# Sliding means of a pooling mixer: shifted adds replaced by products with band constants on TensorE

## The diff under test

For each chunk TensorE now transposes the four 128 x 128 blocks of the normed chunk into a PSUM bank, ScalarE copies the bank to SBUF, and TensorE multiplies each transposed block, in fp32, with a constant 128 x 128 band matrix that holds mean minus identity; a narrow second product of 1, 3, 7 or 15 columns carries the window over from the block before. The band constants (128 x 1088 floats) come by one DMA in place of the reciprocal counts. ScalarE makes the high part straight from PSUM, VectorE the low part. All of this runs by chunks, interleaved with the norm's chunks, where the old form ran by groups behind them. The group products and the order of their weight pieces stay; the banks of their outputs change.

```diff
-        POOL_H, POOL_W, POOL_R, POOL_P = 0, 8, 24, 28
-        POOL_Y = bank[4:6] + bank[0:4] + bank[6:8]
+        POOL_H, POOL_T, POOL_BAND = 0, 8, 24
+        POOL_Y = bank[4:8] + bank[4:8]
...
-        def window_sums(eng, link, g):
...
-            def pool_windows():
...
             def pool_mixer():
-                act.dma_start(wk(POOL_R, 4).rearrange("p (g t) -> p g t", g=4), A["window_rc"].partition_broadcast(P)) \
-                    .then_inc(rc_loaded, 16)
+                act.dma_start(wk(POOL_BAND, 3)[:, 0:4 * (2 * P + 16)], A["pool_band"]).then_inc(band_loaded, 16)
+                base = (n.norm - 1) * DC
+
+                def turned(k):
+                    act.wait_ge(h_turned, k + 1)
+                    nc.scalar.activation(wk(POOL_T + k), bank[k % 2][:], ACT.Copy).then_inc(h_turned_copied, 1)
+
+                def high(k):
+                    act.wait_ge(pooled, k + 1)
+                    nc.scalar.activation(chunk(h_hi, k), bank[2 + k % 2][:], ACT.Copy).then_inc(pooled_hi_ready, 1)
                 for k in range(DC):
-                    e = (n.norm - 1) * DC + k
-                    act.wait_ge(t_ready, e + 1)
+                    act.wait_ge(t_ready, base + k + 1)
                     nc.scalar.activation(wk(POOL_H + k), chunk(sg, k % 2), ACT.Identity,
                                          bias=shift_of(1)[:, k:k + 1]).then_inc(h_hi_ready, 1)
-                for g in range(4):
-                    act.wait_ge(pooled_ready, g + 1)
-                    nc.scalar.activation(chunk(h_hi, 2 * g, 2), wk(POOL_P + 2 * g, 2), ACT.Copy) \
-                        .then_inc(pooled_hi_ready, 1)
-                    if g >= 2:
-                        convert(g)
-                for g in range(4):
-                    if g >= 2:
-                        convert(g + 2)
-                    squares(2 * g)
-                    squares(2 * g + 1)
+                    if k >= 1:
+                        turned(k - 1)
+                    if k >= 2:
+                        high(k - 2)
+                    if k >= 6:
+                        convert(k - 4)
+                turned(DC - 1)
+                high(DC - 2)
+                high(DC - 1)
+                for d in range(DC):
+                    if d in (4, 6):
+                        convert(2 + d // 2)
+                    squares(d)
...
+            def pool_low(k):
+                dve.wait_ge(pooled_hi_ready, k + 1)
+                nc.vector.tensor_tensor(chunk(h_lo, k), bank[2 + k % 2][:], chunk(h_hi, k).bitcast(F32), ALU.subtract) \
+                    .then_inc(h_ready, 1)
...
             def pool_mixer(s):
...
+                def product(g):
+                    dve.wait_ge(unit_done, n.unit + g + 1)
+                    residual(2 * g, POOL_Y[2 * g][:])
+                    residual(2 * g + 1, POOL_Y[2 * g + 1][:])
+                convert(2)
                 coefficients(s)
...
+                product(0)
+                pool_low(5)
+                convert(3)
+                pool_low(6)
+                product(1)
+                pool_low(7)
+                product(2)
+                convert(4)
+                product(3)
+                convert(5)
                 n.unit += 4
...
             def pool_mixer():
-                for g in range(4):
-                    pe.wait_ge(h_ready, (n.norm - 1) * DC + 2 * g + 2)
+                base = (n.norm - 1) * DC
+
+                def turn(k):
+                    pe.wait_ge(h_hi_ready, base + k + 1)
+                    if k >= 2:
+                        pe.wait_ge(h_turned_copied, k - 1)
+                    for t in range(TB):
+                        ins = nc.tensor.transpose(bank[k % 2][:, t * P:(t + 1) * P],
+                                                  wk(POOL_H + k)[:, t * P:(t + 1) * P], ident)
+                    ins.then_inc(h_turned, 1)
+
+                def window(k):
+                    pe.wait_ge(h_turned_copied, k + 1)
+                    if k >= 2:
+                        pe.wait_ge(h_ready, base + k - 1)
+                    dst = bank[2 + k % 2]
+                    tail = 2 ** (k // 2 + 1) - 1
+                    for t in range(TB):
+                        block = wk(POOL_T + k)[:, t * P:(t + 1) * P]
+                        ins = nc.tensor.matmul(dst[:, t * P:(t + 1) * P], block, pool_band(k, t == 0), start=True,
+                                               stop=t == 0)
+                        if t:
+                            ins = nc.tensor.matmul(dst[:, t * P:t * P + tail], wk(POOL_T + k)[:, (t - 1) * P:t * P],
+                                                   pool_band(k, 2), start=False, stop=True)
+                    ins.then_inc(pooled, 1)
+
+                def group(g):
+                    pe.wait_ge(h_ready, base + 2 * g + 2)
                     for m in range(2):
-                        products(POOL_Y[2 * g + m][:], g, (2 * g, 2 * g + 1), h_hi, h_lo, True, True, cols=2 * P,
-                                 col=m * P, more=m == 0)
+                        d = 2 * g + m
+                        if d >= 4:
+                            pe.wait_ge(x_written, n.xchunk + d - 3)
+                        products(POOL_Y[d][:], g, (2 * g, 2 * g + 1), h_hi, h_lo, True, True, cols=2 * P, col=m * P,
+                                 more=m == 0)
+                pe.wait_ge(band_loaded, 16)
+                for k in range(DC):
+                    turn(k)
+                    if k:
+                        window(k - 1)
+                    if k >= 3 and k % 2:
+                        group((k - 3) // 2)
+                window(DC - 1)
+                group(3)
                 n.unit += 4
```

More of the change, by code:

```diff
@@ L213, in build @@
         z_ready = sem("z_ready")
-        win_ready = sem("win_ready")
-        rc_loaded = sem("rc_loaded")
-        pooled_ready = sem("pooled_ready")
+        band_loaded = sem("band_loaded")
+        h_turned = sem("h_turned")
+        h_turned_copied = sem("h_turned_copied")
+        pooled = sem("pooled")
         pooled_hi_ready = sem("pooled_hi_ready")
@@ L313, in rk, with pool_band @@
             return work_r[:, i * S:(i + 1) * S]
-        POOL_H, POOL_W, POOL_R, POOL_P = 0, 8, 24, 28
-        POOL_Y = bank[4:6] + bank[0:4] + bank[6:8]
+        POOL_H, POOL_T, POOL_BAND = 0, 8, 24
+        POOL_Y = bank[4:8] + bank[4:8]
+        def pool_band(k, part):
+            at_, width = POOL_BAND * S + k // 2 * (2 * P + 16) + part * P, P if part < 2 else 2 ** (k // 2 + 1) - 1
+            return work[:, at_:at_ + width]
         FOX_Q, FOX_QH, FOX_K, FOX_KH, FOX_V, FOX_P, FOX_F, FOX_CUM = 0, 2, 4, 6, 8, 10, 18, 19
@@ L750, in _ @@
                 elif step[0] == "pool":
-                    pool_windows()
                     add_squares()
@@ L1339, in low @@
                     if s == 1:
+                        if k >= 2:
+                            pool_low(k - 2)
                         return
@@ L1352, in norm @@
                         low(k - 1)
-                low(DC - 1)
+                if s != 1:
+                    low(DC - 1)
                 n.norm += 1
+            def pool_low(k):
+                dve.wait_ge(pooled_hi_ready, k + 1)
+                nc.vector.tensor_tensor(chunk(h_lo, k), bank[2 + k % 2][:], chunk(h_hi, k).bitcast(F32), ALU.subtract) \
+                    .then_inc(h_ready, 1)
             def coefficients(s):
@@ L1534, in pool_mixer @@
             def pool_mixer(s):
-                base = (n.norm - 1) * DC
+                def product(g):
[3 more added lines that the diff above has]
+                convert(2)
                 coefficients(s)
@@ L2200, in pool_mixer @@
             def pool_mixer():
-                for g in range(4):
-                    pe.wait_ge(h_ready, (n.norm - 1) * DC + 2 * g + 2)
-                    for m in range(2):
-                        products(POOL_Y[2 * g + m][:], g, (2 * g, 2 * g + 1), h_hi, h_lo, True, True, cols=2 * P,
-                                 col=m * P, more=m == 0)
+                base = (n.norm - 1) * DC
[7 more added lines that the diff above has]
+                    ins.then_inc(h_turned, 1)
@@ L2648, in constants @@
     seq = np.stack([np.cos(g), -np.sin(g)]).astype(np.float32)
-    rc = np.stack([1.0 / np.minimum(t + 1, w) for w in (2, 4, 8, 16)]).astype(np.float32)
+    bands = []
+    for w in (2, 4, 8, 16):
+        reach = (i[None] - i[:, None] >= 0) & (i[None] - i[:, None] < w)
+        bands += [reach / w - np.eye(P), reach / np.minimum(i + 1, w)[None] - np.eye(P),
+                  ((P + i[None] - i[:, None] < w) / w)[:, 0:16]]
     inv = (1.0 / (np.float32(10000.0) ** (np.arange(0, 32, 2, dtype=np.float32) / np.float32(32)))).astype(np.float32)
@@ L2658, in constants @@
              for h in (64, 32, 16, 8, 4, 2, 1)] + [i[:, None] == i[None]]
-    return {"consts": c, "dft_seq": seq, "window_rc": rc, "rope_m": rope_m.astype(np.float32),
```

(1 more changed line is left out.)

## What the kernel has to compute

```python
POOL_WINDOWS = (2, 4, 8, 16)

def pool_mixer(h, w_grp, scale):
    hf = h.astype(jnp.float32)
    cs = jnp.cumsum(hf, axis=1)
    cs_pad = jnp.pad(cs, ((0, 0), (POOL_MAX_W, 0), (0, 0)))
    pos = jnp.arange(s_)
    for gi, w in enumerate(POOL_WINDOWS):
        sl = slice(gi * POOL_GROUP, (gi + 1) * POOL_GROUP)
        prev = cs_pad[:, POOL_MAX_W - w:POOL_MAX_W - w + s_, sl]
        cnt = jnp.minimum(pos + 1, w).astype(jnp.float32)[None, :, None]
        outs.append((cs[..., sl] - prev) / cnt - hf[..., sl])
    pooled = jnp.stack(outs, axis=2)
    mixed = jnp.einsum('bsgc,gcd->bsgd', pooled, w_grp.astype(jnp.float32))
    ...
```

## Baseline

| | before |
|---|---|
| time, median of 3 | 3875.69 us (3874.26 to 3875.77) |
| the profiled execution's own time | 3875.1 us |
| its span | 3873.0 us |
| mean granted TensorE clock | 0.983 |
| PE busy | 3719.0 us (96%) |
| DVE busy | 1826.0 us (47%) |
| ACT busy | 1360.0 us (35%) |
| POOL busy | 255.7 us (7%) |
| DMA, mean over the span | 101 GB/s |

### Its profile

How to read it: one execution, slowest core, us unless ns; L and a number is a source line. 1 busy time by engine, 2 the same in 40 slices (tenths; PEclk the granted TensorE clock), 3 DMA queues, 4 the chain that set the end, 5 groups by cost and what they waited for, 6 DMA issues and landing times.

```text
span 3873.0 us, 44934 instructions
## 1 busy us (share of the span) xinstructions
PE 3719.0 (96%) x16592; PEld 2902.9 (75%) x16592; DVE 1826.0 (47%) x2405; ACT 1360.0 (35%) x2102; POOL 255.7 (7%) x154
## 2 busy tenths in 40 slices
PE   6999699999999999999999999999999999999999
PEld 5888478887887777888756677878875666787887
DVE  7743677424333555333354657443333555654332
ACT  3222332223323554232343434332234344433321
POOL 2000200000000000000010101200000010120000
PEclk8999899999999999999999999999999999999999
DMA  7843268433332221333312122333341122232332
GB/s 268 266 135 95 84 213 268 146 100 88 97 96 85 60 64 58 102 94 95 114 47 56 50 69 58 93 92 94 95 118 49 49 59 61 63 90 88 97 94 86
DMA packets 639945, 390.83 MB, mean 101 GB/s; under 512 B 17856, under 2 KB 601408, under 8 KB 638656
## 3 DMA queue, kind: packets, MB, share of 16 engines
q1 hardware_dynamic: 634432, 376.82, 32.9%
q10 hardware_dynamic: 5376, 12.14, 0.9%
HBM read 386.81 MB, written 2.10 MB: 100 GB/s over the span
## 4 chain that ended last, share of the span: by engine, by line
PE 90%; DVE 5%; issue 2%; ACT 1%; POOL 1%; DMA 0%; ACTq 0%; DVEq 0%; POOLq 0%
PE bank L1969 25%; PE bank L1971 24%; PE bank L1970 24%; PE bank L2150 2%; PE bank L2109 1%; PE bank L1984 1%; PE bank L1985 1%; PE bank L1986 1%; PE bank L2142 1%; PE bank L2252 1%; POOL ssum L716 1%; PE bank L2294 1%; PE bank L1995 1%; PE bank L2090 1%; PE bank L2133 1%
## 5 line engine op out<-in xcount | busy, mean ns | idle before, releaser
L1296 DVE TENSOR_TENSOR w_lo<-stage,w_hi 128x1024 fp32r<-128x1024 f32 x564 | 695.7, 1234 | 1432.9 <-ACT w_hi L779 1432.3
L1969 PE MATMUL bank<-h_hi,w_hi 128*128 128x512 f32 x3008 | 1199.9, 399 | 36.9 <-DVE h_lo L1543 27.0
L1971 PE MATMUL bank<-h_hi,w_lo 128*128 128x512 f32 x3008 | 1175.6, 391 | 0.0
L1970 PE MATMUL bank<-h_lo,w_hi 128*128 128x512 f32 x3008 | 1175.4, 391 | 0.0
L779 ACT ACTIVATE w_hi<-stage 128x1024 fp32r<-128x1024 f32 x564 | 596.7, 1058 | 1224.9 <-PE bank L1971 1212.9
L1969 PEld LDWEIGHTS bank<-h_hi,w_hi 128*128 128x128 f32 x3008 | 568.0, 189 | 176.5 <-DVE h_lo L1543 29.4
L1970 PEld LDWEIGHTS bank<-h_lo,w_hi 128*128 128x128 f32 x3008 | 568.0, 189 | 122.2 <-issue 8.0
L1971 PEld LDWEIGHTS bank<-h_hi,w_lo 128*128 128x128 f32 x3008 | 567.1, 189 | 120.3
L1971 PE MATMUL bank<-a_hi,w_lo 128*128 128x512 f32 x1056 | 410.9, 389 | 0.0
L1969 PE MATMUL bank<-a_hi,w_hi 128*128 128x512 f32 x1056 | 410.9, 389 | 0.0
L1970 PE MATMUL bank<-a_lo,w_hi 128*128 128x512 f32 x1056 | 410.9, 389 | 0.0
(11 more groups left out here) (259 smaller groups left out, 3693.9 us busy)
## 6 DMA issues: line engine op xcount, KB each, us to landing
stage<-in_ffn_w_in SPq DMA_DIRECT2D x176, 512.0 KB, 3.8
stage<-in_w_in SPq DMA_DIRECT2D x108, 512.0 KB, 3.8
stage<-in_w_gate_up SPq DMA_DIRECT2D x88, 512.0 KB, 3.7
ada_stage<-in_ada_w SPq DMA_DIRECT2D x128, 256.0 KB, 3.9
work<-in_ada_w SPq DMA_DIRECT2D x128, 256.0 KB, 5.5
stage<-in_ffn_w_out SPq DMA_DIRECT2D x64, 512.0 KB, 3.5
stage<-in_w_down SPq DMA_DIRECT2D x32, 512.0 KB, 3.7
stage<-in_ffn_w_out SPq DMA_DIRECT2D x32, 384.0 KB, 3.1
```

The costliest lines, as they stand in the source:

```text
L1296: nc.vector.tensor_tensor(lo, stage[:, slot * WORDS:(slot + 1) * WORDS], hi.bitcast(F32), ALU.subtract).then_inc(w_lo_ready, 1)
L1969: nc.tensor.matmul(dst, wh, chunk(hi, k), start=first and a == 0, stop=False)
L1970: nc.tensor.matmul(dst, wh, chunk(lo, k), start=False, stop=False)
L1971: ins = nc.tensor.matmul(dst, wl, chunk(hi, k), start=False, stop=last and a == len(ks) - 1)
```

## Expected

It took TensorE's list as the pooling stage's new path: GpSimd's sum at about 467.5 instead of 476.37 saves 9 us at full clock, less 2 us for the clock, net 7 us: 3868.7 us, 80% range 3860 to 3879.

## Timing with the edit

Run time stayed within half a per cent, down by 0.41%.

The changed kernel takes 3859.38 us, the median of six runs (3857.73 to 3864.09); the kernel before, beside it, 3875.82 us (3874.26 to 3877.55). The ratio is 0.9959, with a 95% interval of 0.9946 to 0.9972: 16.4 us less, and by the interval between 11 and 21 us. The profiled execution took 3862.64 us, so it is one of the longer ones.

The account below looks back on a forecast made before the run.

Parts of the forecast that it names:

- TensorE's list: Pooling stage: transposes, band and group products on TensorE become the path; GpSimd's sum starts about 467.5 instead of 476.37, 9 us saved.
- the clock: First transposes: TensorE falls to half clock about 3 us after going idle; 2 us taken off the saving.
- What bounds the stage: Pooling stage: path through VectorE's sums, products and splits before the change, TensorE's work after it; net 7 us saved.
- The price of the transposes: Pooling stage: a chunk's transposes are eight records at 0.115 us each, 0.9 us.
- The band products: Pooling stage: eight records and six short ones per chunk, about 1.4 us; with transposes, eight chunks take 18.6 us.
- the group products: Pooling stage: 2.9 us each at full clock; three come ahead of the last window, 8.6 us.
- The waits between them: Pooling stage: gaps in which TensorE waits for ScalarE's copies add an estimated 2 us.
- The landing of the constants: Before the first transpose: band constants, issued at 432.90, land near 437 with DMA shared with weight loads.
- the way to the slow side: Pooling stage: half clock throughout, list some 27 us longer, partly hidden, ending near 3892 us; slower by over 0.2%: chance 0.13.
- VectorE's sums: Old pooling stage: VectorE's window sums lie on the path to GpSimd's sum of squares at 476.37; no separate size given.

## Review

### Why the prediction was wrong

I predicted 3868.7 us, 7 us less, with a range of 3860 to 3879. Measured: 3859.4 us, 16.4 us less, 0.6 us below the range. The direction and the mechanism held, the size did not. Of the 9.4 us between forecast and measurement, 4.9 are TensorE's list, priced too high; 2 are the clock, which I took off and which took nothing in the execution whose stage ran at full clock; and some 2.6 us are not explained by the stage at all, where I had put the rest of the program at no change.

- **What bounds the stage: right, and the main cause of the outcome.** I said that the path ran through VectorE's window sums, that the change would make TensorE's list the path, and that the gain would be the earlier start of the sum of squares. From the issue of the stage's constants to the start of that sum it took 43.5 us before and 32.7 us in the first profile after, 29.7 us in a second one: 10.8 to 13.8 of the 16.4 us. That shorter stage is the main cause of the gain. That the old path ran through VectorE is shown by a run of the old form without GpSimd's window sums: VectorE's records beside them became 6.9 us shorter in all, and so did the stage. That TensorE's list is the new path is shown by a run with every chunk transposed twice: two chunks and a group product went from 6.71 to 7.60 us, the kernel from 3859.7 to 3862.7 us.
- **The price of the transposes: this is the step that failed.** I read 0.115 us per record from a later stage, rightly, and then gave four transposes eight records, as an fp32 product shows two. A transpose shows one: four take 0.47 us, not 0.92. The row I read could have told it, as its twenty records are the twenty transposes of that stage's loop. Over eight chunks that is 3.6 us too much. The band products (1.4 us a chunk predicted, 1.48 measured) and the group products (2.9 us, measured 2.84 from 444.73 to 447.57) were near. The waits between them, which I put at 2 us, come to about 0.6, 1.4 less: TensorE's stretch from the first transpose to the last window took 24.7 us at full clock, and its parts add up to 15.6 + 8.5 = 24.1 us with 0.6 us over. I had 18.6 + 8.6 + 2 = 29.2 us. These 4.5 us are nearly all of the 4.9 us by which the forecast for full clock missed the execution at full clock: the sum's start 34.6 us after the issue (467.5 less 432.9) against 29.7.
- **The landing of the constants: right.** Predicted near 437 us, 4.1 us after their issue; the first transpose started 3.7 and 3.8 us after it in the two profiles.
- **The clock: right in kind, off in how it acts.** I took off 2 us for half clock at the first transposes. One profile shows half clock for some 7 us, and it cost 3.0 us; another of the same kernel shows none. With TensorE kept busy until the constants were there, the stage took 29.6 us at full clock, but the kernel 3859.8 us, the same as without. So in these two profiles it is a toll of 0 and of 3.0 us, not a fixed one.
- **What I left out: the clock that a longer idle time costs.** As the way to the slow side I named half clock for the whole list, at 3892 us. A part of that is near, and starting the stage inside the norm keeps the kernel off it: its executions took 3857.6 to 3864.1 us. With the same band products behind the norm, TensorE idled 5.8 us, ran at 0.53 on the average from 441 to 458 us, and the kernel took 3874.8 us, hardly less than before the change; with fillers in that gap it took 3867.3 us. The stage took 40.6 us, 33.5 with fillers, and 29.7 with the overlap at full clock. In the fastest of its ten executions the same gap of 5.8 us brought only 6.8 us at half clock and a stage of 34.9 us. So the gain at the median needs both the shorter work and the overlap; how much of the overlap's 15.1 us is the clock is shown for the stage only (7.0 us, beside 3.8 us of longer path).
- **What the old form's 43.5 us were.** I took VectorE's sums as arithmetic. Without GpSimd's part of the sums the stage took 36.5 us: 6.9 us were VectorE slowed beside GpSimd, an add at 2.85 instead of 1.22 us. So the old form's stage falls into three steps on the way to the new one at full clock: 6.9 us slowing beside GpSimd, 3.0 us from the remaining VectorE path to TensorE's list behind the norm (36.5 to 33.5), and 3.8 us overlap (33.5 to 29.7). The first step leaves GpSimd's sums out altogether and the second compares stages at different clocks, so the split is one of paths and not exact to the tenth.
- **What stays open.** The stage explains 10.8 to 13.8 of 16.4 us. Of the rest, this much can be seen: from the start of the sum of squares on, the program took 3396.6 us before and 3394.8 and 3392.5 us in the two profiles after, 1.8 and 4.1 us less, with the same work (ahead of the stage the two were 0.5 and 1.2 us later). TensorE was at half clock there for 71.7 us before, 64.9 and 58.0 us after. Over the nine profiles of this case that part of the program goes with its time at half clock: 3392.5 us at 58.0, 3394.8 to 3396.0 at 64.9 (three profiles), 3396.6 to 3398.9 at 71.7 (four), 3401.7 at 78.5. So the clock is the likely reason of these differences. But the changed kernel with two filler products more was at 71.7 us too, and had 3397.2 us there, with the same median. That the change causes the smaller share is therefore not shown.

### What to carry to other kernels

Count the records of an operation in the trace before pricing a list of them: in this kernel an fp32 transpose is one record and an fp32 product two, and that alone was 3.6 us of a 16 us effect. When work moves to TensorE behind a stage in which it idles, ask first how long the idle time will be: in the execution of typical length the same list took 7 us more behind a gap of 5.8 us than with TensorE kept busy, and starting it chunk by chunk inside the norm was worth 15.1 us at the medians, nearly the whole gain. And where VectorE shares a stretch with GpSimd, compare its operations there with the same ones elsewhere: the difference, 6.9 us here, is what GpSimd's help costs. By an estimate from VectorE's undisturbed records (1.22 us an add, 0.17 us a copy), the four adds and four copies that GpSimd took over would have cost VectorE about 5.6 us, so the help may have cost more than it saved; no run has VectorE do them.

### What the runs showed of the hardware

- The granted clock is not a fixed function of the program. One kernel showed half clock for some 7 us of the stage in one execution and none in the next; the kernel with the stage behind the norm ran from 3865.1 to 3879.2 us, with a mean granted clock from 0.986 down to 0.983. With so few profiles of each kernel, one does not stand for it here.
- TensorE at half clock and 97% busy with transposes and short fp32 products (16.52 of 17.00 us) stayed at half for most of 17 us, at 0.53 on the average, after it had been idle for 5.8 us.
- A VectorE copy of 128x2 elements took 1.85 us and ended within 0.03 us of GpSimd's add beside it; alone it took 0.16 us.
